# Differential attention: second pass of the scores on 64 rows per map, both maps' scores issued together

### What is the reference?

```python
def one_block(qblk):                      # 128 queries
    s = jnp.einsum('bqhcd,bkhcd->bhcqk', qblk, kf) * scale    # c: the two maps
    pr = jax.nn.softmax(s, axis=-1)
    w = pr[:, :, 0] - lam * pr[:, :, 1]
    return jnp.einsum('bhqk,bkhe->bqhe', w, vf)
```

### Which lines change?

The two calls of `scores` per unit become one. The first pass (`kh`, 128 rows) runs for map 0 and then map 1; the second pass (`kl`) uses 64 rows, the high part of the query alone: partitions 0 to 63 for map 0, 64 to 127 for map 1, the two maps in turn for each stretch of keys. For map 1 the halves of `qs` change places, so that its high part lies above. The product of low query and low keys is no longer taken. The scores of unit 0 come between the two gate chunks of the head's start; in the other steps map 1's scores leave the place between the gate's second half and the second group of transposes.

```diff
-                def scores(h, u, c):
+                def scores(h, u):
                     _, q0, k0, n = UNITS[u]
-                    if u == 0 and c == 0:
+                    if u == 0:
                         pe.wait_ge(S["ql"], h + 1)
+                        pe.wait_ge(S["ql1"], h + 1)
                         pe.wait_ge(S["kl"], h + 1)
                         pe.wait_ge(S["kl1"], h + 1)
                         pe.wait_ge(S["cl"], h + 1)
 
                         pe.wait_ge(S["y"], NPV * h + 1)
-                    elif u == 0:
-                        pe.wait_ge(S["ql1"], h + 1)
 
                         pe.wait_ge(S["nk"], h + 1)
-
-                    pe.wait_ge(S["exp"], NX * h + 2 * u + c + 1)
-                    for m, keys in enumerate((kh, kl)):
-                        for at in range(0, n, 512):
-                            width = min(512, n - at)
-                            last = pe.matmul(flat[:, 1536 * c + at:1536 * c + at + width], qs[:, c, q0:q0 + P],
-                                             keys[:, c, k0 + at:k0 + at + width], start=(m == 0), stop=(m == 1))
-                    last.then_inc(S["s"], 1)
+                    parts = [(at, min(512, n - at)) for at in range(0, n, 512)]
+                    for c in range(2):
+                        pe.wait_ge(S["exp"], NX * h + 2 * u + c + 1)
+                        for at, width in parts:
+                            pe.matmul(flat[:, 1536 * c + at:1536 * c + at + width], qs[:, c, q0:q0 + P],
+                                      kh[:, c, k0 + at:k0 + at + width], start=True, stop=False)
+                    for at, width in parts:
+                        for c in range(2):
+                            rows = slice(c * DH, (c + 1) * DH)
+                            last = pe.matmul(flat[:, 1536 * c + at:1536 * c + at + width], qs[rows, c, q0:q0 + P],
+                                             kl[rows, c, k0 + at:k0 + at + width], start=False, stop=True)
+                            if at == parts[-1][0]:
+                                last.then_inc(S["s"], 1)
...
                     a, b = STEP_CHUNKS[0]
                     gate(h, a, 0)
                     gate(h, a, 1)
-                    scores(h, 0, 0)
+                    scores(h, 0)
                     gate(h, b, 0)
                     gate(h, b, 1)
-                    scores(h, 0, 1)
                     for u in range(1, NU):
                         cs = STEP_CHUNKS[u]
-                        scores(h, u, 0)
+                        scores(h, u)
...
                         gate(h, cs[0], 0)
                         turn(h, u - 1, 0)
                         gate(h, cs[0], 1)
-                        scores(h, u, 1)
                         turn(h, u - 1, 1)
...
-                    dve.tensor_tensor(qs[DH:P, 1], qraw[DH:P, 1], qs[DH:P, 1].bitcast(F32), ALU.subtract
+                    dve.tensor_tensor(qs[0:DH, 1], qraw[0:DH, 1], qs[0:DH, 1].bitcast(F32), ALU.subtract
                                       ).then_inc(S["ql1"], 1)
```

### Where does the old version spend its time?

One profiled execution on the slowest core, in us unless ns is written; L12 is line 12 of the kernel. 1 busy time (PEld: TensorE's weight loads), 2 busy tenths in 40 slices (PEclk: granted clock), 3 DMA queues, 4 the chain that ended last, 5 costly groups with the idle time before them and its releaser, 6 DMA issues. The chain is left out here.

```text
span 3625.7 us, 48034 instructions
## 1 busy us (share of the span) xinstructions
PE 3282.8 (91%) x18198; PEld 3057.4 (84%) x18198; DVE 1843.0 (51%) x2355; ACT 1082.4 (30%) x1714; POOL 791.9 (22%) x393
## 2 busy tenths in 40 slices
PE   2588899899999999988999899999999999889999
PEld 1366699889889999966899797988989999867999
DVE  7767342444544573268552332544543762288451
ACT  2244342434434112122211332444442112122221
POOL 3223121221221111122122231122121211122123
PEclk6688999999999999999999899999999999999999
DMA  6466634324422443366544523342423433466534
GB/s 207 151 206 195 213 131 130 117 89 122 129 87 91 153 159 133 127 227 212 181 161 145 179 100 116 117 125 92 122 93 117 156 138 139 146 224 203 178 134 171
DMA packets 222805, 536.29 MB, mean 148 GB/s; under 512 B 37748, under 2 KB 95861, under 8 KB 221206
## 3 DMA queue, kind: packets, MB, share of 16 engines
q1 hardware_dynamic: 215670, 507.95, 41.9%
q10 hardware_dynamic: 6912, 25.17, 2.6%
HBM read 397.80 MB, written 162.28 MB: 154 GB/s over the span
## 5 line engine op out<-in xcount | busy, mean ns | idle before, releaser
L2156 PE MATMUL ps<-hh,w_high 128*128 128x384 f32 x1152 | 409.3, 355 | 5.5 <-ACT attn_fout L2307 4.4
L2156 PE MATMUL ps<-hh,w_low 128*128 128x384 f32 x1152 | 390.0, 339 | 0.0
L2156 PE MATMUL ps<-hl,w_high 128*128 128x384 f32 x1152 | 388.4, 337 | 0.0
L1377 PE MATMUL ps<-hh,w_high 128*128 128x384 f32 x1344 | 310.5, 338 | 7.2 <-PEq L116 7.2
L1377 PE MATMUL ps<-hl,w_high 128*128 128x384 f32 x1344 | 306.2, 335 | 0.0
L1377 PE MATMUL ps<-hh,w_low 128*128 128x384 f32 x1344 | 306.0, 335 | 0.0
L2486 DVE TENSOR_TENSOR attn_wl<-ps,attn_wh 128x512 fp32r<-128x512 f32 (+2 forms) x200 | 117.4, 587 | 291.3 <-ACT attn_wh L2343 291.3
L2466 DVE TENSOR_REDUCE attn_nmax<-ps 128x1 f32<-128x1280 f32 x144 | 195.3, 1356 | 135.7 <-PE ps L2179 135.6
L1377 PEld LDWEIGHTS ps<-hh,w_high 128*128 128x128 f32 x1344 | 239.9, 188 | 11.7 <-POOLq L1476 7.8
L2333 ACT ACTIVATE low<-ps,attn_nmax 128x1280 f32<-128x1280 f32 x144 | 176.7, 1227 | 231.1 <-DVE attn_nmax L2466 231.1
L1377 PEld LDWEIGHTS ps<-hl,w_high 128*128 128x128 f32 x1344 | 240.7, 189 | 0.0
(11 more groups left out here) (301 smaller groups left out, 7284.6 us busy)
## 6 DMA issues: line engine op xcount, KB each, us to landing
tables<-in_dft_conv SPq DMA_DIRECT2D x64, 512.0 KB, 4.2
gates<-attn_fout SPq DMA_DIRECT2D x144, 192.0 KB, 3.2
branch_gate<-gates SPq DMA_DIRECT2D x48, 576.0 KB, 4.0
w_raw<-in_w_mg ACTq DMA_DIRECT2D x48, 512.0 KB, 4.0
mixin_grow<-in_w_ada SPq DMA_DIRECT2D x48, 512.0 KB, 3.6
conv_dh<-tables SPq DMA_DIRECT2D x96, 256.0 KB, 2.9
conv_dl<-tables SPq DMA_DIRECT2D x96, 256.0 KB, 3.5
aux<-qk SPq DMA_DIRECT2D x64, 288.0 KB, 6.3
```

The costliest lines, as they stand in the source:

```text
L1377: last = pe.matmul(dst, w[:, b, k, :], x[:, k, cols], start=(k == 0 and n == 0), stop=(k == KD - 1 and n == 2))
L2156: last = pe.matmul(ps[:, X_BANK, 0:CH], w[:, j % 2, k, :], x[:, k, (c % 3) * CH:(c % 3 + 1) * CH], start=(k == 0 and n == 0), stop=(k == K ...
```

### How fast was the old version?

| what | value |
|---|---|
| time | 3632.62 us (3628.2 to 3634.34) |
| profiled execution, span | 3625.7 us |
| PE busy | 3282.8 us, 91% |
| DVE / ACT / POOL busy | 1843.0 / 1082.4 / 791.9 us |
| PE busy from 640 to 1200 us (attention of layer 0 in it) | 520.43 of 560 us |
| PE busy from 2080 to 2780 us (attention of layer 1 in it) | 663.45 of 700 us |
| granted clock in both stretches | 0.99 |

### What was expected?

TensorE was taken to bound the attention. Overlap gains 35 us, less 19 us for mode changes, some 16 us; losses of 20 and 8 us, less 4 us back, make 24 us: 3641 us predicted, range 3615 to 3667 us.

### Did it help?

The kernel needs nearly the same time, 0.43% more.

The changed kernel took 3644.58 us (median of 6 runs) where the kernel before took 3631.51 us beside it: ratio 1.0043, 95% interval 1.0032 to 1.0054, so 13 us slower. The profiled execution's span is 3643.3 us.

A forecast was written before the change was run, and what follows sets the result against it.

The forecast's parts named there:

- The gain of the half-height pass: Second pass of both maps' scores: overlapping matmuls save about 0.55 us a unit, 35 us over 64 units, some 16 us net.
- changing between 128 and 64 rows: Around each unit's second pass: draining TensorE costs 0.2 us in and 0.1 us out, 19 us in all.
- The waits on bank 7: In the steps, only four transposes cover ScalarE's emptying of bank 7: 0.35 us lost for 7 steps in 8 heads, 20 us.
- The head's start: First scores also wait for map 1's low query part: 1.2 us in 7 heads, 8 us lost, before 4 us back.
- come back in unit 1: The wait for the first unit's probabilities gets shorter by an estimated 0.5 us a head, 4 us back.

### Why was the prediction right, and what it had missed?

The forecast was 3641 us, 8 us more than the 3632.62 us known then (24 us lost, 16 us gained); the kernel took 3644.58 us against 3631.51, slower by 13 us. The direction holds, the size nearly, but not all terms of the sum do, and the one that decides wasn't in it. That the total came so close is luck: errors offset each other, as told below.

**The main cause: longer waits at the head's start, and the clock that falls behind them.** With the scores of units 0 and 1 put back to the old order and everything else left changed, the kernel took 3630.91 us against 3629.71, ratio 1.000. The whole 13 us hang on the first two units of each head. A head's start is here the way from turning the keys to the first scores of unit 2, its steps the way from there to unit 8; the later heads are heads 1 to 3 of each layer. With nothing changed in the old kernel but that the first scores wait for map 1's low query part, it took 17 us more (ratio 1.0044). That wait alone moved the first scores by about 1.0 us (they start 7.1 to 7.7 us behind the turning of the keys in the later heads, before 6.1 to 6.6), some 8 us in eight heads; the rest came with a granted clock of 0.50, which is 1.2 of 2.4 GHz, behind the wait and behind the next one. In one head of the changed kernel the engine idled 2.52 us ahead of the first scores and 1.62 us in unit 1, and behind both its gate matmuls started 0.32 us apart instead of 0.17. With the scores of unit 0 alone put back the kernel still took 3641.5 us, since map 1's scores of unit 1, moved forward, then waited 2.46 us.

How much of it is clock is read by heads of one run. The six later heads of the changed kernel needed 27.83, 28.19 and 27.75 us to reach unit 2 where all from the first scores to unit 2 ran at full clock (in the second it did not fall in the whole start, in the two others it had fallen earlier, in the gate chunk that the wait covers), and 29.56, 31.35 and 30.77 us where the clock fell once or twice; before it was 27.24 us on average. The waits themselves thus cost 0.7 us a head, about 4 us in six heads, and the clock the other 8 of the 12 us. The clock was never varied alone, so this split is a comparison of heads and no experiment.

The Trainium skill, in TensorE: Matmul & The Clock Gate, section HAM oscillation, says that a TensorE left waiting long enough is throttled to half its rate and that the work behind the wait starts cold. The traces agree, with 0.50 behind the idle of 2.52 us, but not each time. The kernel before idled 1.96 us ahead of its first transposes and stayed at 1.00 in all later heads, while in both first heads the clock fell behind the same idle. And head 2 of layer 0 of the changed kernel idled 2.43 us ahead of its first scores and kept its full clock (timeline of PE, then a window of 10 us behind the wait: busy time of PE, PEld, DVE, ACT and POOL, granted clock, DMA share, GB/s):

```profile
927.70 1.41 PE L2177 MATMUL ps<-attn_kh,attn_qs 128*128 128x512 f32 x6 [2.43 <-DVE attn_qs L2462]
...
928.00:938.00 10.00, 8.38 (x48) 6.82 (x46) 4.38 (x6) 4.58 (x6) 2.11 (x2) 1.00 0.54 162
```

What decides whether a wait of this length lets the clock fall stays open here.

**The gain of the half-height pass: the overlap was right, the net too high.** I had taken 0.55 us saved a unit and 0.3 us lost by changing between 128 and 64 rows, 0.25 us net, 16 us in all. The six matmuls of the two maps' second pass took 0.78 us in place of 1.16, so they do run together, but save 0.38 us and not 0.55. Around them the first pass took 1.24 us instead of 1.15, and the four small matmuls behind held the engine for 0.47 us instead of 0.36. Both maps' scores took 2.31 us before and 2.02 us after, and with the 0.11 us behind them 0.18 us is left of the 0.25 us forecast. In the whole stretch from unit 2 to unit 8 the same order with 128 rows took about 73.8 us and with 64 rows 73.1 us: 0.66 us a head in six long units, 0.11 us a unit. That is 5.3 us in the steps of eight heads; at the same rate all 64 units would give an estimated 7 us, where 16 us were forecast. With unit 0 put back, the kernel took 3641.5 us with 64 rows and 3649.6 us without them; the rest of these 8.1 us lies at the heads' starts, where without them the clock fell in all six later heads instead of four. The Trainium skill, in TensorEngine Tiling (Array Packing), section Key Properties, says that a change of tiling mode drains the engine; the 0.09 us ahead and the 0.11 us behind agree with that.

**The waits on bank 7: about as dear as forecast, but mostly paid for.** For the waits until ScalarE has emptied bank 7 I had taken 0.35 us in 7 steps of 8 heads, 20 us. In the kernel after, four transposes ahead of a gate chunk hold the engine for 0.82 us and four ahead of the product with the values for 0.91 us, where it was 0.35 us before. Summed over a head's steps, the ways from a transpose to the gate chunk or product behind it took 0.5 us before and 3.4 us after: 2.9 us a head, 23 us in eight heads. The idle time shows less of it, since it counts from the end of the last matmul and matmuls overlap: 3.9 and 3.5 us in the attention of layer 0, before 2.2 us. Here is the table of waits of PE in that layer, of the kernel after (columns: operation, what it waited for, us in total, times, longest):

```profile
PE ps L2156 <- ACT attn_fout L2309: 3.9, 12, 0.5
...
PE ps L2224 <- ACT attn_fout L2309: 3.5, 12, 0.3
```

and of the kernel before:

```profile
PE ps L2197 <- issue: 5.4, 8, 0.7
...
PE ps L2156 <- ACT attn_fout L2307: 2.2, 4, 0.5
```

What I had missed is the first line of before: transposes (L2197) idled 5.4 us in eight places, two in each head. The profile names no releaser, but in one of the places a VectorE operation that they wait for ended at 1000.02 us and they started at 1000.12: the scores and half a gate chunk ahead of them were too short for the vector engine's work. With both maps' scores in front that wait is gone. The new order in all costs the steps about 0.7 us a head, 6 us in eight heads, not 20, and the 64 rows give 5.3 us of that back: from unit 2 to unit 8 a later head took 73.06 to 73.10 us before and 73.11 to 73.22 us after.

**The head's start: the waits were forecast well.** That the first scores would wait 1.2 us longer a head for map 1's low query part was foreseen, and in the later heads they came 1.15 us later on average (7.55 us behind the turning of the keys, before 6.40); 0.5 us a head was to come back in unit 1, and 0.42 us did (from the first scores to unit 2 20.42, 20.46 and 20.41 us in the heads at full clock, before 20.84; the gain of the 64 rows in units 0 and 1 is part of it). What failed is the step from the wait to its price: I had counted a wait as its own length. The 4 us of that term were right, and the 8 us of the clock were nowhere in the sum. The total came close because the steps, forecast at a loss of 4 us (16 us gained, 20 us lost), came out level, so that the missing 8 us were in part made up.

### What carries over to other kernels?

A wait in front of a nearly always busy TensorE is to be priced with the granted clock behind it, and that is read in narrow windows, since the mean over the stage moved only from 0.99 to 0.98 here. It is read over several heads, too, since a wait of much the same length let the clock fall in one head and not in another. When work is moved out of a place, look at both sides: what it used to cover there, and which wait it now shortens where it goes. Half-height matmuls in turn do overlap, but a short burst of them gives much of its gain back at the change of modes.

### What did the runs show of the hardware?

The same vector operation, subtracting two operands of 64 x 1152 in SBUF, took 4.99 us when it began during GpSimd's subtraction of 128 x 2048 (1055.77 to 1060.60) and 1.34 us at the start of a layer, behind GpSimd's. Another, of 128 x 256, took 4.70 us at the start of a layer, during GpSimd's (648.45 to 654.04), where it took 0.43 us when it had begun just ahead of it. Both ended only when GpSimd's was over, 1.20 and 0.27 us after it. A subtraction of 128 x 512 with one operand in PSUM took 0.69 us during GpSimd's (at 1056.20) and 0.68 us behind it (at 654.23). So it was the operations with both operands in SBUF that were held up, and the late low query part of map 1 comes from that. Timeline of the kernel after, first head of layer 0 and then a later head:

```profile
648.45 5.59 POOL L2400 TENSOR_TENSOR attn_kl<-aux,attn_kh 128x2048 fp32r<-128x2048 f32 x1 [57.65 <-ACT attn_kh L2321]
...
649.61 4.70 DVE L2457 TENSOR_TENSOR attn_kl<-aux,attn_kh 128x256 fp32r<-128x256 f32 x1
...
654.84 1.34 DVE L2462 TENSOR_TENSOR attn_qs<-aux,attn_qs 64x1152 fp32r<-64x1152 f32 x1
...
1055.72 0.43 DVE L2457 TENSOR_TENSOR attn_kl<-aux,attn_kh 128x256 fp32r<-128x256 f32 x1 [1.34 <-ACT attn_kh L2321]
1055.77 4.83 POOL L2400 TENSOR_TENSOR attn_kl<-aux,attn_kh 128x2048 fp32r<-128x2048 f32 x1 [7.22 <-ACT attn_kh L2321]
...
1056.81 4.99 DVE L2462 TENSOR_TENSOR attn_qs<-aux,attn_qs 64x1152 fp32r<-64x1152 f32 x1
```
